# A decoder trunk kernel: vector engine for early modulation, shared queries, unit-by-unit expert rows in nine slots

### What does this kernel compute?

```python
for layer in range(2):
    mod = silu(c) @ ada_w[layer] + ada_b[layer]
    sh1, sc1, g1, sh2, sc2, g2 = split(mod, 6)
    h = rms_norm(x, norm_mix_g[layer]) * (1 + sc1) + sh1
    if layer == 0:
        q, k, v, u = split(h @ ab_w_in)
        y = concat(dilated_attention(rms(q), rms(k), v), multiscale_pool(u)) @ ab_w_out
    else:
        y = short_gated_conv(h, w_in, conv_w, w_out)
    x = x + g1 * y
    h = rms_norm(x, norm_ffn_g[layer]) * (1 + sc2) + sh2
    # peer_ffn: top 16 of 128 sub-keys twice, top 16 of their 256 sums
    q = h @ w_q                                  # 8 heads x 256
    expert, g = product_key_top16(q, key1, key2) # 8 x 16 per token
    act = gelu(einsum('td,thkd->thk', h, u_tab[expert]))
    x = x + g2 * einsum('thk,thkd->td', g * act, v_tab[expert])
```

### Which lines change?

Six things differ:

- Modulation tiles of parts 2, 3 and 4 of layer 0 are formed on DVE by new steps (`dmod`), from the same weights; PE keeps only the last sum (`mod`).
- The output projection of layer 0 is split: the pooling half (`outp`) goes ahead of the attention half (`out`).
- All loads for the first modulation tiles are issued ahead of those of the input projection, and the front has a new order.
- A query step of heads 4 to 7 works on both chunks at once, and its weights are loaded once in each layer.
- Each head's lookup is placed 14 to 6 pair-steps ahead of its first gather.
- A step handles one unit and not two, the ring has nine slots and not eight; the first four gathers wait only for the input projection that used their slots.

```diff
 BLK = 32
 QUAD = P // BLK
-GS = 2
+GS = 1
+STEP = 2 // GS
 UNITS = PH * PK * QUAD // 4
 GG = UNITS // GS
 HG = GG // PH
-RING = 8
+VISIT_STEPS, HEAD_STEPS = GG // STEP, HG // STEP
+RING = 9
 LEAD = RING // GS
 WR = 3
-SR = 4
+SR = 3
...
+VECTOR_PARTS = ((0, 2), (0, 3), (0, 4))
+
+SHARED = 4
...
+        if (layer, parts[0]) in VECTOR_PARTS:
+            return [s for i in tiles for s in (("dmod", layer, i, 0), ("dmod", layer, i, 1), ("mod", layer, i))]
...
-        steps = [("out", v, i) for i in range(OUT_TILES)]
+        if v // CHUNKS:
+            steps = [("out", v, i) for i in range(OUT_TILES)]
+        else:
+            steps = [s for i in range(OUT_TILES) for s in (("outp", v, i), ("out", v, i))]
...
-        return [s for h in heads for s in (("query", v, h), ("key", v, h))]
+        return [s for h in heads for s in (("query", v, h), ("key", v, h))[int(h >= SHARED and v % CHUNKS == 1):]]
...
-    def lookups(v, heads):
-
-        heads = list(heads)
-        steps = queries(v, heads[:1])
-        for n, h in enumerate(heads):
-            steps += between(routing(v, [h]), queries(v, heads[n + 1:n + 2]), 1)
-        return steps
...
+        first, last = first * STEP, last * STEP
...
+    def lookup(v, h):
+
+        base = VISIT_STEPS * v + HEAD_STEPS * h
+        lane(queries(v, [h]) + routing(v, [h]), base - 14, base - 6)
 
     for layer in range(LAYERS):
-        va, vb, g0 = CHUNKS * layer, CHUNKS * layer + 1, GG * CHUNKS * layer
+        va, vb, g0 = CHUNKS * layer, CHUNKS * layer + 1, VISIT_STEPS * CHUNKS * layer
         if layer:
             lane([("finish", va - 1)], g0 + 1, g0 + 2)
-            lane(normed(vb, 0), g0 + 2, g0 + 5)
-            lane(convolution(vb), g0 + 5, g0 + 15)
-            lane(projection(vb) + normed(vb, 1), g0 + 15, g0 + 20)
+            lane(normed(vb, 0), g0 + 2, g0 + 4)
+            lane(convolution(vb), g0 + 4, g0 + 13)
+            lane(projection(vb) + normed(vb, 1), g0 + 13, g0 + 18)
+            lane(mods(layer, (5,)), g0 + 30, g0 + 46)
         else:
-            lane(attention(1) + projection(1) + normed(1, 1), g0 + 1, g0 + 18)
-        lane(lookups(va, range(2, PH)), g0 + 2, g0 + 2 + HG * (PH - 2))
-        lane(lookups(vb, range(PH)), g0 + 20, g0 + 50)
-        lane(mods(layer, (5,)), g0 + 30, g0 + 46)
-        lane(replicas(vb), g0 + 50, g0 + 58)
+            lane(attention(1) + projection(1) + normed(1, 1), g0 + 1, g0 + 17)
+            lane(mods(layer, (5,)), g0 + 20, g0 + 36)
+        lane(replicas(vb), g0 + 50, g0 + 60)
         end = g0 + 66
         lane([("finish", va)], end, end + 1)
         if layer + 1 < LAYERS:
             nxt = va + CHUNKS
-            lane(mods(layer + 1, (0, 1)), g0 + 50, g0 + 64)
-            lane(mods(layer + 1, (2, 3, 4)), g0 + 64, end)
-            left = g0 + CHUNKS * GG - 6 - end
-            lane(normed(nxt, 0) + convolution(nxt) + projection(nxt) + normed(nxt, 1) + queries(nxt, [0])
-                 + between(routing(nxt, [0]), queries(nxt, [1]) + replicas(nxt), 1) + routing(nxt, [1]), end + 1, end + left)
-
-    order = [("norm", 0, 0)] + mods(0, (0, 1)) + normed(0, 0)[1:] + [("in", 0, 0), ("in", 1, 0), ("qknorm", 0)]
-    order += normed(1, 0) + [("in", 2, 0), ("in", 3, 0)] + [("qkT", 0, i) for i in range(2)]
-    order += [("pool", 0), ("poolout", 0)]
-    order += between(attention(0), [("in", i, 1) for i in range(IN_TILES)] + mods(0, (2,)), 1)
-    order += [("qknorm", 1)] + projection(0) + mods(0, (3, 4)) + normed(0, 1)
-    order += queries(0, [0]) + between(routing(0, [0]), queries(0, [1]) + replicas(0), 1) + [("wg", 0, 0)]
-    order += [("qkT", 1, i) for i in range(2)] + [("pool", 1), ("poolout", 1)] + routing(0, [1])
+            lane(mods(layer + 1, (0, 1)), g0 + 36, g0 + 46)
+            lane(mods(layer + 1, (2, 3, 4)), g0 + 46, end)
+            lane(normed(nxt, 0) + convolution(nxt) + projection(nxt) + normed(nxt, 1), end + 1, g0 + 112)
+            lane(replicas(nxt), g0 + 114, g0 + 124)
+    for v in range(VISITS):
+        for h in range(PH):
+            if v or h > 1:
+                lookup(v, h)
+
+
+
+    d = iter([s for part in (2, 3, 4) for s in mods(0, (part,)) if s[0] == "dmod"])
+    order = [("norm", 0, 0)] + mods(0, (0, 1)) + normed(0, 0)[1:]
+    order += [("in", 0, 0), ("norm", 1, 0), next(d), ("in", 1, 0), next(d)] + normed(1, 0)[1:]
+    order += [("qknorm", 0), ("mod", 0, 4), ("in", 2, 0), next(d), ("qkT", 0, 0), ("qkT", 0, 1), next(d), ("in", 3, 0)]
+    order += [("score", 0, 0), ("mod", 0, 5), ("pool", 0), ("score", 0, 1), next(d), ("in", 0, 1), ("probT", 0, 0), next(d)]
+    order += [("poolout", 0), ("value", 0, 0), ("mod", 0, 6), ("in", 1, 1), next(d), ("probT", 0, 1), ("qknorm", 1), next(d)]
+    order += [("value", 0, 1), ("outp", 0, 0), ("mod", 0, 7), ("attout", 0), next(d), ("in", 2, 1), ("attT", 0), next(d)]
+    order += [("outp", 0, 1), ("mod", 0, 8), next(d), ("in", 3, 1), next(d), ("out", 0, 0), ("out", 0, 1), ("mod", 0, 9)]
+    order += [("outread", 0, 0), ("outread", 0, 1)] + normed(0, 1)
+    order += queries(0, [0]) + between(routing(0, [0]), queries(0, [1]) + replicas(0), 1)
+    order += [("qkT", 1, i) for i in range(2)] + [("pool", 1), ("poolout", 1)]
+    lane([("wg", 0, 0)] + routing(0, [1]), 0, 3)
     for n in range(VISITS * GG):
...
+            for r in range(3, first):
+                load(r)
             for n in range(2 * IN_TILES):
                 in_load(n)
-                if 3 + n < first:
-                    load(3 + n)
+                if n % 2:
+                    load(first + n // 2)
...
-                if n < LEAD:
-                    wait_full(pool, "in", IN_TILES - 1, 1)
+                if n < 4:
+                    wait_full(pool, "in", 2 + n // 2, 1)
+                elif n < LEAD:
                     wait_full(pool, "poolout", 1)
+                    wait_full(pool, "pool", 1)
                     wait_full(pool, "qkT", 1, 1)
...
+                both = h >= SHARED
                 if h == 0:
                     wait_hT(v, 1)
+                elif h == SHARED:
+                    wait_hT(v + 1, 1)
                 r = entry["query", v, h]
                 wait_wring(pe, r)
                 bank = open_bank("query", v, h)
+                n = T if both else P
                 w = weights_at(r, "p (s k n) -> p s k n", s=2, k=KC)
                 for s in range(2):
                     for k in range(KC):
-                        last = nc.tensor.matmul(bank[:, s * P:(s + 1) * P], w[:, s, k, :], hT[:, k, c * P:(c + 1) * P],
+                        last = nc.tensor.matmul(bank[:, s * n:(s + 1) * n], w[:, s, k, :],
+                                                hT[:, k, 0:T] if both else hT[:, k, c * P:(c + 1) * P],
...
+            def dmod(layer, i, half):
+
+
+                r = entry["dmod", layer, i, half]
+                if half == 0:
+                    before = [s for s in nth if s[0] == "mod" and nth[s] == nth["mod", layer, i] - 2]
+                    wait_full(dve, *before[0])
+                wait_wring(dve, r)
+                w = weights_at(r, "p (q n) -> p q n", q=4)
+                for q in range(4):
+                    k = 4 * half + q
+                    scale = silu32[:, k, 31:32]
+                    if k == 0:
+                        last = nc.vector.tensor_scalar(modsum[:, i % 2, :], w[:, q, :], scale, None, ALU.mult)
+                    else:
+                        last = nc.vector.scalar_tensor_tensor(out=modsum[:, i % 2, :], in0=w[:, q, :], scalar=scale,
+                                                              in1=modsum[:, i % 2, :], op0=ALU.mult, op1=ALU.add)
+                    if q < 3:
+                        link(last)
+                last.then_inc(mod_added, 1)
+                dve.wait_ge(mod_added, nth["dmod", layer, i, half] + 1)
```

More of the change, by code:

```diff
@@ L47 @@
 CONV_PAIRS = KC // 2
+VECTOR_PARTS = ((0, 2), (0, 3), (0, 4))
+SHARED = 4
 ROW_PARTS = (2, 5)
 COLUMN_PARTS = {0: 0, 1: 1, 3: 2, 4: 3}
-COST = {"modpart": 2.2, "mod": 1.2, "norm": 5.0, "normT": 1.5, "in": 7.0, "out": 7.0, "outread": 1.4, "hrep": 2.0,
+COST = {"modpart": 2.2, "dmod": 3.0, "outp": 3.5, "mod": 1.2, "norm": 5.0, "normT": 1.5, "in": 7.0, "out": 7.0, "outread": 1.4, "hrep": 2.0,
         "query": 3.6, "key": 0.6, "score": 3.0, "probT": 1.0, "value": 1.0, "attout": 1.0, "attT": 1.0, "conv": 10.5,
@@ L131, in trunk @@
             if v or h:
-                lane([("wg", v, h)], GG * v + HG * h - 1, GG * v + HG * h)
+                lane([("wg", v, h)], VISIT_STEPS * v + HEAD_STEPS * h - 1, VISIT_STEPS * v + HEAD_STEPS * h)
+    def lookup(v, h):
+        base = VISIT_STEPS * v + HEAD_STEPS * h
+        lane(queries(v, [h]) + routing(v, [h]), base - 14, base - 6)
     for layer in range(LAYERS):
-        va, vb, g0 = CHUNKS * layer, CHUNKS * layer + 1, GG * CHUNKS * layer
+        va, vb, g0 = CHUNKS * layer, CHUNKS * layer + 1, VISIT_STEPS * CHUNKS * layer
         if layer:
             lane([("finish", va - 1)], g0 + 1, g0 + 2)
```

(94 more changed lines are left out.)

### What does the profiler show before the change?

One profiled execution on the slowest core, in us unless ns is written; L12 is line 12 of the kernel. 1 busy time (PEld: TensorE's weight loads), 2 busy tenths in 40 slices (PEclk: granted clock), 3 DMA queues, 4 the chain that ended last, 5 costly groups with the idle time before them and its releaser, 6 DMA issues.

```text
span 1788.2 us, 19522 instructions
## 1 busy us (share of the span) xinstructions
PE 1007.2 (56%) x7048; PEld 484.6 (27%) x7048; DVE 1021.8 (57%) x2396; ACT 402.8 (23%) x1245; POOL 617.0 (35%) x548
## 2 busy tenths in 40 slices
PE   4698767466644555655555459765664533333333
PEld 1353643144312212432122127533331200000000
DVE  1202455789996324444466665569999655555554
ACT  1121342223323112111122221123333311111111
POOL 0000044433333313343444442223432544444442
PEclk9898768587866666776766569878886755555555
DMA  9208399999998998999999999999998899999997
GB/s 392 117 1 310 114 380 417 421 421 403 421 389 362 421 421 340 419 421 421 422 421 421 421 421 399 421 419 406 417 420 347 346 422 422 422 421 421 421 422 304
DMA packets 94005, 676.26 MB, mean 378 GB/s; under 512 B 10556, under 2 KB 11068, under 8 KB 11988
## 3 DMA queue, kind: packets, MB, share of 16 engines
q0 software_dynamic: 73728, 536.90, 72.8%
q1 hardware_dynamic: 20180, 138.10, 19.1%
HBM read 673.91 MB, written 1.05 MB: 377 GB/s over the span
## 4 chain that ended last, share of the span: by engine, by line
DMA 42%; PE 22%; DVE 22%; issue 6%; POOL 5%; ACT 4%; SPq 0%; ACTq 0%; POOLq 0%; DVEq 0%
DMA t_ring<-in_uv,t_ids 34%; DVE t_ring L1180 9%; DMA t_wring<-in_ada 6%; POOL t_ring L514 5%; PE p_b L777 3%; PE p_t L726 3%; PE p_a L777 2%; PE p_a L712 2%; PE p_a L608 2%; PE p_b L608 2%; DMA t_wring<-in_w_q 2%; ACT t_wt L962 1%; DVE t_cand L1127 1%; PE p_a L693 1%; PE p_b L712 1%
## 5 line engine op out<-in xcount | busy, mean ns | idle before, releaser
L1180 DVE CUSTOM_DVE_ANT_0 t_ring<-t_ring,t_hrep 128x1024 f32<-128x1024 f32 x512 | 629.4, 1244 | 484.1 <-DMA t_ring<-in_uv,t_ids 476.3
L514 POOL DMA_INDIRECT t_ring<-in_uv,t_ids x512 | 581.7, 1136 | 932.3 <-PE p_a L777 467.4
L777 PE MATMUL p_b<-t_ring,t_wt 128*32 128x512 f32 x1024 | 225.5, 974 | 359.7 <-ACT t_wt L962 359.7
L777 PE MATMUL p_a<-t_ring,t_wt 128*32 128x512 f32 x1024 | 183.7, 801 | 208.7 <-ACT t_wt L962 208.6
L956 ACT ACTIVATE t_gel<-t_dots 128x2 f32<-128x2 f32 x256 | 51.8, 203 | 850.3 <-DVE t_dots L1180 836.5
L777 PEld LDWEIGHTS p_b<-t_ring,t_wt 128*32 128x32 f32 x1024 | 25.4, 134 | 535.9 <-ACT t_wt L962 529.2
L726 PE MATMUL p_t<-t_hT,t_wring 128*128 128x128 f32 x1024 | 145.2, 309 | 13.2 <-DMA t_wring<-in_w_q 8.5
L726 PEld LDWEIGHTS p_t<-t_hT,t_wring 128*128 128x128 f32 x1024 | 140.2, 223 | 39.5 <-issue 28.0
L962 ACT ACTIVATE t_wt<-t_wg,t_gel 128x32 f32<-128x32 f32 x512 | 136.8, 314 | 24.5 <-ACT t_gel L956 1.1
L534 POOL TENSOR_TENSOR t_wg<-t_ident,t_gs 128x512 f32<-128x512 f32 x32 | 35.1, 1097 | 214.1 <-ACT t_gs L940 213.5
L777 PEld LDWEIGHTS p_a<-t_ring,t_wt 128*32 128x32 f32 x1024 | 24.1, 123 | 280.6 <-ACT t_wt L962 265.0
(11 more groups left out here) (161 smaller groups left out, 1048.7 us busy)
## 6 DMA issues: line engine op xcount, KB each, us to landing
t_wring<-in_ada SPq DMA_DIRECT2D x48, 1024.0 KB, 10.4
t_wring<-in_w_q SPq DMA_DIRECT2D x32, 1024.0 KB, 9.8
t_wring<-in_w_conv SPq DMA_DIRECT2D x24, 1024.0 KB, 11.2
t_wring<-in_w_out SPq DMA_DIRECT2D x16, 1024.0 KB, 9.1
t_ring<-in_uv,t_ids POOLq DMA_INDIRECT x512, 13.9
t_hrep<-in_w_in SPq DMA_DIRECT2D x4, 1024.0 KB, 13.0
t_ring<-in_w_in SPq DMA_DIRECT2D x4, 1024.0 KB, 15.9
t_x<-in_x SPq DMA_DIRECT2D x1, 1024.0 KB, 7.5
```

The lines of the kernel that those rows point to most:

```text
L514: nc.gpsimd.indirect_dma_start(out=ring[:, u % RING, :], out_offset=None, in_=a[f"uv{v // CHUNKS}"], in_offset=bass.IndirectOffsetOnAxis(a ...
L777: last = nc.tensor.matmul(bank[BLK * b:BLK * b + BLK, :], wt[:, n % 2, s, :], ring[:, u % RING, D + half * NT:D + (half + 1) * NT], start= ...
L1180: last = nc.vector.tensor_tensor_reduce(out=ring[:, u % RING, 0:D], in0=ring[:, u % RING, 0:D], in1=hrep[:, v % CHUNKS, u % QUAD, :], scal ...
```

### How long did it take before?

| | before |
|---|---|
| time, median of 3 | 1793.62 us (1793.07 to 1794.05) |
| profiled execution, its span | 1790.0 us, 1788.2 us |
| busy: PE, DVE, POOL, ACT | 1007.2, 1021.8, 617.0, 402.8 us |
| DMA moved, mean rate | 676.26 MB, 378 GB/s |
| of it gathered rows | 536.90 MB |
| rate in 0 to 60, 60 to 120, 120 to 225 us | 379, 1, 181 GB/s |
| rate in 225 to 400, 400 to 560, 560 to 700 us | 413, 391, 402 GB/s |
| rate in 1200 to 1300, 1300 to 1400 us | 411, 357 GB/s |

### Faster or slower?

New time over old: 0.9453, so faster.

| | before | after |
|---|---|---|
| median time | 1793.34 us (1790.36 to 1794.05, 4 runs) | 1693.9 us (1691.61 to 1699.17, 4 runs) |
| first gather issued | 225.5 us | 164.9 us |
| bytes moved | 676.26 MB | 667.87 MB |
| busy PE, DVE, ACT | 1007.2, 1021.8, 402.8 us | 1176.9, 1057.1, 475.1 us |
| mean clock granted to TensorE, as a share of full speed | 0.698 | 0.788 |

PE is TensorE, DVE VectorE, ACT ScalarE and POOL GpSimd. The ratio of the two is 0.9453, with a 95% interval from 0.9428 to 0.9477; in the difference of the medians that is 99 us. The profiled execution after the change took 1693.97 us, with a span of 1692.2 us, 96.0 us less than the span before.

The account below looks back on a forecast made before the run. The kernel was taken as bound by one chain of PE, DVE and weight loads until about 227 us, then by the DMA engines. Savings of 55 + 20 + 28 us gave 1690 us, range 1660 to 1735.

Parts of the forecast that it names:

- 55 us of earlier start: Ahead of the first gather: it was expected near 172 us, 55 us earlier than about 227 us.
- 20 us of fewer bytes: Query weights: 8 of the 32 loads go, 8.4 MB of 676.26 MB, worth 20 us at 421 GB/s.
- 28 us of better stream: After the gathers start: about half of 54 us lost against 421 GB/s was to return, 28 us.
- The kernel is bound by the DMA engines once the gathers run: From about 227 us on: DMA engines were taken as the limit, 421 GB/s at a DMA share of 1.01.
- The picture of DMA engines that stand nearly still ahead of the gathers: Before about 227 us: one chain of PE, DVE and weight loads binds; DMA moves 1 GB/s between 60 and 120 us.
- The earlier loads: In the front: loading the first modulation tiles ahead of the projection weights should bring some 12 us.
- Moving the modulation to DVE: In the front: taking the twelve tile halves of parts 2 to 4 off the chain should bring about 25 us.
- The earlier norm and the lighter waits of the first gathers: In the front: the earlier norm and the first gathers' lighter waits together should bring about 18 us.
- DVE has room for the new sums.: In the front: DVE, busy 12 of 60 us, was said to have room for the moved modulation sums.
- three causes: In the stream: evenly spread lookups, a ninth slot and slots freed one by one should together return 28 us.
- The way to be slower: Gathers' matmuls on PE: 1.93 us a unit; with ACT's hand-off exposed, 2.4 us and 1830 us in all; slower 0.04.

### Why was the prediction right?

It gave 1690 us, with a range of 1660 to 1735 us, and 1693.9 us was measured. **The main cause is the front**, the work ahead of the first gather: with the front put back alone the changed kernel takes 54 us more (1748.0 us), and put alone into the kernel before it saves 48 us (1746.2 us), half of the 99 us. The other half comes, in the order in which the parts were added by runs, from the even placing of the work between the gathers, of the lookups above all (1749.9 to 1715.2 us, 35 us), and from the shared queries (1715.2 to 1693.9 us, 21 us). The unit steps and the ninth slot were worth about 9 us on top of the even placing (1703.2 against 1693.9 us, in runs whose spreads touch) and nothing measurable without it (1749.9 against 1746.2 us, in overlapping spreads).

The three terms of the forecast, 55 us of earlier start, 20 us of fewer bytes and 28 us of better stream, came out at 60.6, 20 and 15.4 us of the span. That the sum fell within 4 us of the time is in part luck: what the front gave beyond its term set off nearly half of what the stream fell short of its own.

- *The kernel is bound by the DMA engines once the gathers run, so the start counts nearly in full.* Held. From 230 us to the last issue the changed kernel moves 418 GB/s, where the old one moved 409 GB/s from 290 us on. Putting the first gather back by 60.2 us cost 54.1 us. The picture of DMA engines that stand nearly still ahead of the gathers fits 60 to 120 us alone (1 GB/s): over the whole front of the kernel before they moved 185 GB/s, and the sum rightly took those 42 MB off.
- *The front ends 55 us earlier.* 60.6 us were measured (225.5 to 164.9 us; the 227 us of the forecast were read from a later gather). The sum was near, but two of its three terms were not. The earlier loads were to give 12 us: the first input projection starts at 49.9 us with the old front and between 35.7 and 40.3 us in six runs with the new one, 10 to 14 us. Moving the modulation to DVE was to give 25 us: kept on PE in the new order, it delayed the first gather by 11.2 us and the time by 12.9 us, and 4.3 us of the 11.2 come ahead of the first input projection, where two runs with the sums on DVE were as late, so 7 to 8 us are the price of the sums. The earlier norm and the lighter waits of the first gathers were to give 18 us: the order between that projection and the transposes for the queries gave 29.6 us (143.1 to 113.5 us from one to the other, old front against new order on PE), and the steps from those transposes to the first gather 9.8 us (32.1 to 22.3 us). What was mis-sized is the price of PE's modulation: much of it was three waits for weights, 19 us on the chain with the old front, and the new order removes those whichever engine does the sums.
- *DVE has room for the new sums.* Held only in the mean: DVE is busy 33 of 60 us from 60 to 120 us, but one block of four sums (0.76 us each) stands on the chain at 100 us, ahead of TensorE.
- *Fewer query loads give 20 us.* Held: with the sharing undone alone the kernel took 1715.2 us, 21.3 us more.
- *Half of the stream's 54 us of losses come back, 28 us.* This was the weakest step: 15.4 us came back. In mid-stream the loss fell from 42 to 10 us, more than forecast. But the forecast left out that the new front slows the first gathers. In their first 65 us the rate is 357 GB/s in place of 406, which takes 8 us back; with the front put back alone it was 395 GB/s, and with the front put alone into the kernel before 344 GB/s, so the new front brings it. That it is the second head's lookup, which the new order puts behind the first gather, is argued, not shown. The end takes another 7 us. The forecast also named three causes without telling them apart; the placing is the one that carries the stream.
- *The way to be slower: TensorE, with one unit's matmuls at a time, becomes the limit.* It did not. Its time for the gathers' matmuls rose, from 409 to 666 us for 512 units (225.5 + 183.7 us on the page before, 347.7 + 318.7 us after), so a unit cost 1.30 us in the mean and not 1.93. At its fullest in the stream TensorE was busy 80.9 of 100 us (from 1000 to 1100 us, where the rate was 415 GB/s). The granted clock also stood higher with single units: 0.772 to 0.792 in the profiled runs that have them, 0.690 to 0.700 in those with pairs. Less TensorE time did not help: pairs, with 962 us of it in place of 1177, made the kernel 9 us slower. The dip to 394 GB/s about 1,100 us costs some 4 us. TensorE is nearly full just ahead of it (34.9 of 40 us from 1045 us), but it is as full from 605 to 645 us, where the rate is 420 GB/s, and whether it is the cause was not tested.

What stays open: the placing was not run with pairs and shared queries apart, and the ninth slot was not parted from the unit steps, so the 9 us belong to the two together. Why the first input projection starts up to 4.7 us apart in runs with the same front is not known either. The pieces do not add up the same way in every order: undone from the changed kernel, front, slots and sharing give 54, 9 and 21 us, and the placing, undone with the sharing already gone, 35 us, which is 119 us for the 99 us measured.

### What carries over to other kernels?

Once a stream runs at the rate of the DMA engines, the time that can still be won lies where it does not: before it starts, in crowded stretches, and at its end; cut the trace at those points and price each by its shortfall in bytes. Spread the work between the transfers evenly by the busiest engine of each stretch before making the buffers deeper or the steps finer: here a ninth slot and single-unit steps gave nothing measurable while the lookups of both chunks stood together and DVE was busy 35 to 37 of 40 us in such stretches. And before moving work to another engine to shorten a chain, look at what the chain waits for there: much of what seemed to be PE's work was a wait for weights, and an order in which the weights come early took it away without the move, 49 of the 60 us by which the first gather came earlier.

### What did the runs show of the hardware?

At the end of the stream the data rate does not fall at once. The DMA view of the kernel after, in 40 slices from 1660 to 1692 us (0.8 us each: busy tenths, then GB/s), and then of the kernel before from 1758 to 1788 us (0.75 us each):

```profile
DMA  9999999999999641000000000000000000000590
GB/s 410 410 420 451 399 440 399 420 420 430 451 399 410 266 184 72 31 31 20 31 31 20 31 20 31 31 0 0 0 0 0 0 0 0 0 0 0 215 415 26
```

```profile
DMA  9999999999999999999976410000000000000690
GB/s 415 415 415 426 415 448 404 426 404 426 448 393 459 415 382 415 415 448 393 448 306 284 208 55 33 0 0 0 0 0 0 0 0 0 0 0 0 268 415 16
```

After the change ten slices, 8 us, stand at 20 to 31 GB/s, and one of sixteen engines would have 26 GB/s of 421 GB/s. So most likely one DMA engine ran up to three units behind the others (8 us at 26 GB/s are 0.21 MB, and a sixteenth of a unit is 0.066 MB), and a unit counts as landed only with its last piece: DVE starts the last eight units 2.5 us apart, right on to 1681.69 us. The Trainium skill, "DMA: Bandwidth & Descriptors", section "Why a DMA increments its semaphore by 16 and not by 1", says that a DMA issued by GpSimd is counted by all 16 engines, which finish independently. The trace agrees: while the data rate stands at a sixteenth, units go on landing 2.5 us apart. Before the change this tail took two slices, 1.5 us, and that is most of the 7 us that the end lost.

The ninth slot alone does not bring the tail. With nine slots, unit steps and the new front, but the old placing and unshared queries, the data ended without it (1720 to 1751 us, in slices of 0.775 us):

```profile
DMA  9999999999999999999999642000000000000690
GB/s 444 402 444 402 444 402 444 402 444 391 455 381 455 391 444 402 455 391 444 402 444 391 254 190 95 32 0 0 0 0 0 0 0 0 0 0 0 243 418 16
```

With the queries unshared alone the tail stood as after the change, 7.5 us at 22 to 33 GB/s. So what lets one engine fall behind stays open.

The Trainium skill, "DMA: Bandwidth & Descriptors", section "Where 436 GB/s comes from", puts the ceiling of the fabric at the ports of SBUF at 435 GB/s. The trace agrees in that the rate stays below it, with 421 GB/s sustained over most of the run.
